# A hybrid decoder step: waits between page gathers, and page numbers worked out ahead of the first norm

## The edit

GpSimd waits after every fourth index gather (one sequence) until these have landed; with the keys of sequences 5, 6 and 4 after every fourth, and with those of 0 to 3 and 7 after every eighth. The keys of sequence 4 are no longer asked for behind the index pages but behind those of 5 and 6. The first index gather additionally waits for all eight shifts of the first norm. VectorE works out the page numbers ahead of the first norm instead of behind it, with `rsum` as scratch in place of `gsm`; the small constants that it needs for that lie in the part of the table that is loaded first, which grows from 161 to 174 columns.

```diff
-               ("newbias", NSM), ("rep", 2 * P), ("repT", 2 * NSM), ("headsel", NH), ("iota", PTOP), ("low", 1), ("page16", NPG),
-               ("row", 1), ("half64", 2), ("low64", 1)]
-CONST_FIRST = P + NSM + 1
+CONST_PARTS = [("ident", P), ("sum4", NSM), ("eps", 1), ("low", 1), ("page16", NPG), ("row", 1), ("half64", 2), ("low64", 1),
...
+CONST_FIRST = P + NSM + 1 + 1 + NPG + 1 + 2 + 1
...
-            def fetch_keys(b):
+            def fetch_keys(b, pause):
 
                 for g in range(NPG):
                     fetch(keys_of(b)[:, g * PAGE:(g + 1) * PAGE], key_rows, key_at[:, NPG * b + g:NPG * b + g + 1], k_landed[b])
+                    if (g + 1) % pause == 0:
+                        pool.wait_ge(k_landed[b], 16 * (g + 1))
 
             pool.wait_ge(page_rows_ready, 1)
+            pool.wait_ge(h_ready, DC)
             for b in range(NB):
                 for q in range(4):
                     fetch(ibT[:, b, q, :], index_rows, index_at[:, 4 * b + q:4 * b + q + 1], i_landed[b])
-            fetch_keys(4)
+                pool.wait_ge(i_landed[b], 16 * 4)
...
             pool.wait_ge(*scored[0])
-            fetch_keys(5)
-            fetch_keys(6)
+            for b in (5, 6, 4):
+                fetch_keys(b, 4)
             pool.wait_ge(*attended[0])
             for b in range(KB):
-                fetch_keys(b)
+                fetch_keys(b, 8)
             pool.wait_ge(a_ready, 1)
-            fetch_keys(NB - 1)
+            fetch_keys(NB - 1, 8)
...
+            dve.wait_ge(in_ident, 16)
+            dve.wait_ge(in_pages, 16)
+            page_of = stat[:, 0:NB * NPG].rearrange("p (b g) -> p b g", g=NPG)
+            L.tell(cp(stat[:, 0:NB * NPG], pages[:, :]))
...
+            L.tell(ts(index_at[:, 16:32], rsum[:, 0:2, :].rearrange("p a b -> p (a b)"), cv["low64"][:, 0:1], None, ALU.add), page_rows_ready)
             dve.wait_ge(consts_ready, 4)
             dve.wait_ge(in_front, 16)
             dve.wait_ge(in_x, 16)
```

More of the change, by code:

```diff
@@ L48 @@
 Z_K, Z_V, Z_QI, Z_KI, Z_WI = C_K - C_ATT, C_V - C_ATT, C_QI - C_ATT, C_KI - C_ATT, C_WI - C_ATT
-CONST_PARTS = [("ident", P), ("sum4", NSM), ("eps", 1), ("cos", 3 * 32), ("sin", 3 * 32), ("causal0", P), ("causal1", 2 * P),
-               ("newbias", NSM), ("rep", 2 * P), ("repT", 2 * NSM), ("headsel", NH), ("iota", PTOP), ("low", 1), ("page16", NPG),
-               ("row", 1), ("half64", 2), ("low64", 1)]
-CONST_FIRST = P + NSM + 1
+CONST_PARTS = [("ident", P), ("sum4", NSM), ("eps", 1), ("low", 1), ("page16", NPG), ("row", 1), ("half64", 2), ("low64", 1),
+               ("cos", 3 * 32), ("sin", 3 * 32), ("causal0", P), ("causal1", 2 * P), ("newbias", NSM), ("rep", 2 * P),
+               ("repT", 2 * NSM), ("headsel", NH), ("iota", PTOP)]
+CONST_FIRST = P + NSM + 1 + 1 + NPG + 1 + 2 + 1
 def const_table():
@@ L1339, in free @@
                 dve.sem_inc(d_free, 1)
+            dve.wait_ge(in_ident, 16)
+            dve.wait_ge(in_pages, 16)
+            page_of = stat[:, 0:NB * NPG].rearrange("p (b g) -> p b g", g=NPG)
+            L.tell(cp(stat[:, 0:NB * NPG], pages[:, :]))
+            L.tell(tt(page_of, page_of, cv["page16"].unsqueeze(1).broadcast_to([P, NB, NPG]), ALU.mult))
+            L.tell(dve.tensor_reduce(nmax[:, :], page_of, AX, ALU.add))
+            L.tell(ts(page_rows[:, :], nmax[:, :], cv["low"][:, 0:1], None, ALU.add), wait=False)
+            L.tell(cp(stat[:, 0:NB * NPG], pages[:, :]))
+            L.tell(ts(key_at[:, :], stat[:, 0:NB * NPG], float(PAGE), cv["row"][:, 0:1], ALU.mult, ALU.add), wait=False)
+            pair_of = stat[:, 0:NB * NPG].rearrange("p (c v) -> p c v", v=2)
+            L.tell(tt(pair_of, pair_of, cv["half64"].unsqueeze(1).broadcast_to([P, NB * 4, 2]), ALU.mult))
+            L.tell(dve.tensor_reduce(rsum[:, 0:2, :].rearrange("p a b -> p (a b)"), pair_of[:, 0:16], AX, ALU.add))
+            L.tell(ts(index_at[:, 0:16], rsum[:, 0:2, :].rearrange("p a b -> p (a b)"), cv["low64"][:, 0:1], None, ALU.add))
+            L.tell(dve.tensor_reduce(rsum[:, 0:2, :].rearrange("p a b -> p (a b)"), pair_of[:, 16:32], AX, ALU.add))
+            L.tell(ts(index_at[:, 16:32], rsum[:, 0:2, :].rearrange("p a b -> p (a b)"), cv["low64"][:, 0:1], None, ALU.add), page_rows_ready)
             dve.wait_ge(consts_ready, 4)
@@ L1377, in _ @@
             L.tell(cp(rep_bf[:, :], cv["rep"][0:NSM, :]), wait=False)
[L1378 to L1391, removed]
             L.tell(dve.memset(stat[:, 0:30], 1.0))
```

## The computation

```
z = modulate(rmsnorm(x)) @ w_in         # conv parts | q k v | qi ki wi | two gates
# sample sequences b = 0..7, four queries each:
ki = concat(pool_ki[page_table[b]], ki_new)      # index keys: 1024 past + new
score = sum_h wi[h] * relu(qi[h] . ki)
sel = top_k(score, 256)
o = softmax(q . k[sel] / 8) @ v[sel]             # k, v also from the paged pools
x = x + gate1 * ((sigmoid(ga)*conv + sigmoid(gb)*(o @ w_attn)) @ w_out)
x = x + gate2 * peer(modulate(rmsnorm(x)))       # 16 of 16384 experts a head, 8 heads
```

## Baseline

| | us |
|---|---|
| median of 3 runs | 1163.03 (1160.22 to 1163.48) |
| the profiled execution | 1162.29 |
| its span | 1160.5 |
| TensorE busy in the span | 965.1 |
| VectorE busy | 719.6 |
| ScalarE busy | 393.7 |
| GpSimd busy | 378.3 |

### Profiler output for the unedited kernel

The page is one execution under the profiler, slowest core; times in us unless marked ns, Lnnn a source line. Parts: engine busy times, 40 slices in busy tenths (PEclk is TensorE's granted clock), DMA queues, the critical chain, the costliest instruction groups (busy, mean ns, idle before and its releaser), DMA issues.

```text
span 1160.5 us, 11127 instructions
## 1 busy us (share of the span) xinstructions
PE 965.1 (83%) x3276; PEld 488.4 (42%) x3276; DVE 719.6 (62%) x1790; ACT 393.7 (34%) x1127; POOL 378.3 (33%) x410
## 2 busy tenths in 40 slices
PE   4948899933999999999999987777787877878787
PEld 2414687622667775555544432222222222222222
DVE  1205587785715498766766688888884544545554
ACT  2101131300122144454455444434444333333333
POOL 0470105075020023334343433333333333333330
PEclk9968899976999999999999999999999999999999
DMA  9814214343754479999999999999999999999994
GB/s 372 353 53 154 80 73 183 114 162 114 285 217 183 159 324 416 413 422 421 421 421 421 421 421 422 421 422 421 421 422 420 422 422 420 423 420 422 422 423 171
DMA packets 52497, 380.06 MB, mean 327 GB/s; under 512 B 7139, under 2 KB 7315, under 8 KB 11094
## 3 DMA queue, kind: packets, MB, share of 16 engines
q0 software_dynamic: 46016, 312.90, 65.6%
q1 hardware_dynamic: 6134, 66.11, 14.6%
q10 hardware_dynamic: 288, 0.35, 0.1%
HBM read 377.75 MB, written 1.59 MB: 327 GB/s over the span
## 4 chain that ended last, share of the span: by engine, by line
DMA 39%; PE 39%; issue 8%; DVE 8%; ACT 4%; another core or an unknown queue 1%; POOL 0%; DVEq 0%; SPq 0%; ACTq 0%; POOLq 0%
DMA big<-peer_uv,oT 36%; PE twoA L591 8%; PE twoD L950 7%; PE twoD L952 6%; PE twoA L889 4%; PE twoD L829 3%; DMA big<-weight_rows 3%; DVE big L1834 2%; PE twoA L511 1%; PE twoD L817 1%; DMA r<-peer_uv,oT 1%; PE twoA L728 1%; ACT big L1271 1%; PE twoA L859 1%
## 5 line engine op out<-in xcount | busy, mean ns | idle before, releaser
L1064 POOL DMA_INDIRECT big<-peer_uv,oT x259 | 245.2, 947 | 481.9 <-PE twoD L952 368.5
L950 PE MATMUL twoD<-big 128*128 128x512 f32 x518 | 283.8, 630 | 99.4 <-ACT big L1271 99.0
L1834 DVE CUSTOM_DVE_ANT_0 big<-big,twoA 128x1024 f32<-128x1024 f32 x146 | 178.2, 1221 | 144.7 <-DMA big<-peer_uv,oT 143.3
L952 PE MATMUL twoD<-big 128*128 128x512 f32 x518 | 265.4, 594 | 0.0
L950 PEld LDWEIGHTS twoD<-big 128*128 128x128 f32 x518 | 82.9, 189 | 272.5 <-ACT big L1271 239.3
L1834 DVE CUSTOM_DVE_ANT_0 big<-big,twoD 128x1024 f32<-128x1024 f32 x113 | 137.9, 1221 | 67.5 <-DMA big<-peer_uv,oT 64.0
L1266 ACT ACTIVATE oT<-oT 128x1 f32<-128x1 f32 x288 | 58.7, 204 | 349.8 <-DVE oT L1834 346.1
L952 PEld LDWEIGHTS twoD<-big 128*128 128x128 f32 x518 | 98.7, 191 | 124.5 <-issue 124.5
L591 PE MATMUL twoA<-hT,big 128*128 128x288 f32 x448 | 118.8, 421 | 5.0 <-issue 5.0
L1271 ACT ACTIVATE big<-ctab,oT 128x128 f32<-128x128 f32 x288 | 116.2, 403 | 9.4
L591 PEld LDWEIGHTS twoA<-hT,big 128*128 128x128 f32 x448 | 86.4, 197 | 33.5 <-issue 10.6
(11 more groups left out here) (338 smaller groups left out, 1060.6 us busy)
## 6 DMA issues: line engine op xcount, KB each, us to landing
big<-weight_rows SPq DMA_DIRECT2D x24, 2048.0 KB
big<-weight_rows SPq DMA_DIRECT2D x8, 1024.0 KB, 5.0
big<-peer_uv,oT POOLq DMA_INDIRECT x259, 22.8
r<-weight_rows SPq DMA_DIRECT2D x1, 2048.0 KB, 11.9
big<-weight_rows SPq DMA_DIRECT2D x1, 1312.0 KB
xT<-token_rows SPq DMA_DIRECT2D x1, 1152.0 KB, 7.7
out_y_prompt<-r SPq DMA_DIRECT2D x2, 512.0 KB
r<-key_rows,key_at POOLq DMA_INDIRECT x40
```

The lines of the kernel that those rows point to most:

```text
L950: pe.matmul(acc[0][:, :], diag[j % NDG], row[:, 0:512], start=(s == 0), stop=(s == SLOTS[t] - 1), skip_group_check=True)
L952: mm = pe.matmul(acc[1][:, :], diag[j % NDG], row[:, 512:D], start=(s == 0), stop=(s == SLOTS[t] - 1), skip_group_check=True)
L1064: pool.indirect_dma_start(pairs[home[i]], None, peer_uv, bass.IndirectOffsetOnAxis(ap=eidx[:, t, s:s + 1], axis=0)).then_inc(row_in[home[i ...
L1834: dve.tensor_tensor_reduce(out=row, in0=row, in1=h2tok[t][:, :], scale=1.0, scalar=0.0, op0=ALU.mult, op1=ALU.add, accum_out=dots[:, t, s: ...
```

## Timing with the edit

Change in run time: -5.2%.

| | us | ratio to the kernel before, 95% interval |
|---|---|---|
| before | 1163.24 (1160.22 to 1164.35, 10 runs) | 1 |
| after | 1103.42 (1097.45 to 1106.97, 9 runs) | 0.9483 (0.9462 to 0.9505) |
| after, the profiled execution | 1100.83, span 1099.0 | |

The change takes 5.2% off. The forecast was 1089, the range 1080 to 1131: the time lies inside, 14 us above the forecast. The median is that of nine executions; two more are on record, the profiled one of 1100.83 and one of 1111.08.

A forecast was written before the change was run, and what follows sets the result against it. Bound of the first 339 us: three bursts of gapless GpSimd gathers that stop the other engines. Sample scores start 75.4 us earlier (338.76 to 263.3), less 2 for the clock, 73.4: from 1162.3 to 1089 us; range 1080 to 1131.

The forecast's parts named there:

- burst 2: 16 gathers in a row, 184.1 to 203.98 us (24 after the change); freeing the others was to give 4.1 us.
- burst 3: 40 gathers in a row, 230.45 to 280.2 us; VectorE's 24 rounds to take 69.8 instead of 79.8 us, 10.0 less.
- Rival (d): The bursts only coincide with the holes: gathers move, holes in the other engines stay, 1160 to 1166 us; chance 0.04.
- Whether a pause frees the others: In all bursts: recovery of 0.16 us a gather, 0.6 us for 4, 1.3 for 8, against the pause; others run.
- (a): Pauses of 4 free the engines, pauses of 8 don't; third burst stays, 5 to 18 us longer: 1131 us; chance 0.11.
- (c): Any pause is too short for the recovery, so the bursts only get longer: 1197 us, slower; chance 0.08.
- The length of a pause: GpSimd's wait for a landing behind each group of gathers: 0.9 to 3.7 us.
- Burst 1: 40 gathers, 40.31 to 90.1 us; TensorE's blocks to end at 96.5 instead of 133.0, 36.5 us; index pages just in time.
- The page numbers: VectorE's eleven steps moved ahead of the norm: at most 3.1 us, done at 17.0 before 22.47, so cost nothing.
- The 2 us taken off for the clock: Taken from the 75.4 us gain: TensorE waits 3 us at the mask, then runs at a slower clock; leaves 73.4.
- Rival (b): Gains held in part: 1 to 2 us at each of 19 groups, 10 to 25 us lost: 1100 to 1115; chance 0.18.
- The two costs for late pages: With the worst pauses, index pages late by 8 us and keys for the sample scores by some 6 us.

The follow-up runs named there:

- the kernel with four clears: Changed kernel, but four clears of a spare tile behind each four index gathers instead of a landing wait, scratch memory 4096: 1090.96 us, ratio 0.9370.

## Afterwards

### Why the prediction was right, and where it was off

**What bounds the kernel.** Right. The holes belong to the gathers: with pauses they go, without them they come back, each with the end that its burst gives it. Where they begin was read less well: the 9 us of burst 2 are counted to the end of ScalarE's last copy, and its next one was not due before 195.5 (the end of the 16th of TensorE's matmuls from 191.47), so it says nothing of the eighth gather. In burst 3 the reading holds. Rival (d), that the bursts only coincide, is out, and with it what was concluded from the Trainium skill beside it, that a gather could take only its share from others. By "DMA: Bandwidth & Descriptors" (Issuing engines are not separate DMA queues) DMAs of all engines share the same 16 DMA engines and interleave. No run here speaks against that for the bytes. It says nothing of what happens here, where TensorE got 23 matmuls through in 35 us while the DMA engines were busy for 16% of it.

**Whether a pause frees the others.** Right in sign for four and for eight, so rivals (a) and (c) are out. The measure that it used was not the right one, though. It compared the length of a pause with a recovery of 0.16 us a gather. The recovery is real (0.15 to 0.17 us in six bursts), but it isn't what a gather needs. In burst 3, 0.20 us more for each gather was not enough (holes of 4.38 and 8.16 us), and 0.40 was.

**The length of a pause** is the term that was mis-sized: 0.9 to 3.7 us forecast, 2.46 us from issue to landing measured without weights and 6.92 with them, which leaves GpSimd idle for 1.7 and for 4.3 to 6.4. Both ends had been read wrongly from the earlier trace rows. At the lower one the bytes had passed after 0.9 us, but the landing that a wait sees comes later. At the upper one no byte had moved after 3.7 us; that is the least that such a gather takes, and it was taken for the most. Nor were three of eight groups beside weights, as forecast, but five: those whose pause is 4.3 us or more. A group of four was forecast at 8.7 us with weights and 5.9 to 7.2 without; the groups took 9.9 to 11.3 and 6.2 to 7.7. The Trainium skill's 2.0 us and bytes/436e3 ("DMA: Bandwidth & Descriptors", Anatomy of one DMA), 2.15 us by estimate, was near the 2.46 without weights, and far from the 6.92.

**Burst 1.** The steps of TensorE and VectorE were right to within 1 us: the third projection ends at 77.6 (forecast 77.4), the blocks start at 78.59 (78.4), the index scores could start at 95.67 (96.5). VectorE's answer to 98.04 in the earlier trace rows:

```profile
63.02 0.83 DVE L1437 TENSOR_TENSOR r<-zall 128x640 f32<-128x640 f32 x1 [25.34 <-ACTq L1119]
```

with 62.8 forecast. The index pages were forecast for 91 to 97, at the worst 105; the last one landed at 110.0. "Just in time" became 37.3 - 23.9 = 13.4 us late. That one step, through the pause's length and the number of long ones, is nearly the whole miss: where VectorE's rounds start, 28.2 us are won instead of 40.6, and at the sample scores 62.8 instead of 75.4, 12.6 fewer. For the profiled execution, for which 1089 was made, the miss is 11.8 us (1100.83). The other 2.6 are what the median lies above it.

**The page numbers** cost nothing, as forecast: eleven steps from 13.94 to 16.4, and VectorE still begins the norm at 22.06 (22.47 before).

```profile
13.94 0.20 DVE L1347 CAST stat<-pages 128x64 f32<-128x64 int32 x1 [13.94 <-DMA ctab<-consts]
...
22.06 1.95 DVE L1376 RECIPROCAL rstd<-rstd 128x288 f32<-128x288 f32 x1 [5.64 <-ACT rstd L1099]
```

They bring nothing that can be measured either, beside the pauses. Of gathers that start 4.3 us earlier the last group landed only 0.1 us earlier.

**Burst 2** gave 28.2 - 23.9 = 4.3 us, forecast 4.1. **Burst 3** gave 9.7 us on VectorE's rounds, forecast 10.0, and the mask is what TensorE waits for. Both right. The 2 us taken off for the clock were about right too: from the sample scores to the values the shift falls from 62.8 to 61.3.

**Rival (b)**, gains held in part, named the time (1100 to 1115) but not the cause. What it said of groups of eight is true: ScalarE stood idle 3 to 5 us near their ends. In the changed kernel's profile that cost nothing, since TensorE was done with its work 1.7 us before the mask; in the kernel with four clears, whose code in this burst is the same, it cost 10 us. It may be part of why the changed kernel's times spread from 1097.45 to 1111.08 us, which wasn't tested.

**The range.** The forecast's own band was 1083 to 1097, and the time lies above it. The two costs for late pages that the range takes in, 8 and 6 us, would give 1103 as well, but 6 of them were for keys, and no key was late: all 13.4 us were lost at the index pages. Beyond that the range was wide for rivals (a) and (b). That the time lies in it is in part luck.

**What stays open** is which part of the chip is held. The runs exclude a full scratch memory, GpSimd's being busy as such, and full DMA engines; a limit of eight gathers under way is not enough to free the others. They show that the mean interval of the gathers decides. All gathers of the three bursts are of 64 KB, so whether their number, their rows or their bytes count wasn't tested. Nor was whether the engines wait for their instructions to be loaded. The DMA queues that the profile calls "instruction" moved nothing from 61 to 96 us in the kernel before, and three packets in the changed one. That fits such a wait, and it fits as well that held engines work through fewer instructions, so it settles nothing.

### What to carry to other kernels

When several engines stop at once and the profile names no waiting for it, lay their holes beside GpSimd's gathers: a row of them a minimal interval apart can hold everyone, here at 16% busy DMA engines. Space them by time, by a GpSimd instruction of some 0.5 us behind each one (one of 0.1 us freed nobody), rather than by waiting for landings, whose length depends on what else streams (here 1.7 to 6.4 us of idle time). And when a wait for a landing is to be costed, take it from rows of the same load, from issue to the release of the waiting engine; how soon the bytes pass is less than that.

### What the runs showed of the hardware

Gathers of 64 KB issued 1.25 us apart (0.95 us of GpSimd each) held TensorE, ScalarE and VectorE: VectorE's 24 rounds took 79.8 instead of 70.1 us, ScalarE was first late at about the eighth gather in burst 3, TensorE ran undisturbed to the eighteenth in burst 1 and the eleventh in burst 3. While held, TensorE took single matmuls 1.4 to 3.5 us apart instead of 0.44. The others were free 0.15 to 0.17 us for each gather of the row behind its end (2.4 us behind 16, 6.3 to 6.7 behind 40). The same gathers 1.65 us apart held nobody over 40 of them, but for 0.72 us of TensorE. At 1.45 us 32 went through in one stretch and 40 did not in another. A landing is seen 2.46 us behind the issue with the DMA engines nearly free, and was seen 6.92 us behind it with weights streaming. A clear of 8 columns (0.12 us) between two gathers takes no time of its own, since it fits into the 0.30 us between them.
